# The half turn of a rotary embedding by transfers between SBUF partitions instead of by matmuls

### What is the reference?

```python
SEQ, D_MODEL, HEAD_DIM, N_HEADS_DIFF, DEPTH = 512, 1024, 64, 4, 2

def partial_rotary(t, cos, sin):
    half = ROT_DIM // 2          # ROT_DIM = 16
    t1, t2, rest = t[..., :half], t[..., half:ROT_DIM], t[..., ROT_DIM:]
    return jnp.concatenate([t1 * cos - t2 * sin, t2 * cos + t1 * sin, rest], axis=-1)

for l in range(DEPTH):
    h = rms_norm(x, attn_pre_g[l])
    proj = h @ w_in[l]
    qa, ka, va, qb, kb, vb, f_logit = jnp.split(proj, split_at, axis=-1)
    qa = partial_rotary(qa.reshape(b, s, 2 * N_HEADS_DIFF, HEAD_DIM), cos, sin)
    ka = partial_rotary(ka.reshape(b, s, 2 * N_HEADS_DIFF, HEAD_DIM), cos, sin)
    ...
    oa = diff_attention(qa, ka, va, lam)
    ob = forgetting_attention(qb, kb, vb, log_f)
    x = x + rms_norm(concatenate([oa, ob]) @ w_out[l], attn_post_g[l])
    x = x + rms_norm((silu(h2 @ w_gate[l]) * (h2 @ w_up[l])) @ w_down[l], ffn_post_g[l])
```

### What does the change do?

The rotation matrix leaves the constants, and its 16 products (8 tiles in each of 2 layers) leave TensorE's queue and their banks. For each tile GpSimd's queue issues four transfers of 8 partitions x 512 words from the scratch tile to a tile of zeros, with the halves exchanged; the minus sign moves into the frequencies. The tiles of zeros are the last quarters of the forgetting heads' query and key tiles, which are cleared by GpSimd at the start of each layer. The product with the sines reads the transferred tile from SBUF and stands two steps behind the feature tile instead of one. Step 4's scores still wait for the keys that fill step 1.

```diff
--- before.py
+++ after.py
@@ -59,8 +59,8 @@
 NVEC = _at
 
 
-K_ID, K_ROT, K_TRI, K_MASK, K_FREQ, K_HOT = 0, 128, 256, 768, 896, 897
-NCONST = 897
+K_ID, K_TRI, K_MASK, K_FREQ, K_HOT = 0, 128, 640, 768, 769
+NCONST = 769
 NTABLE = K_HOT + T
 
 
@@ -68,11 +68,6 @@
 
     c = np.zeros((P, NTABLE), np.float32)
     c[:, K_ID:K_ID + P] = np.eye(P)
-    for m in range(P):
-        if m % HD < 8:
-            c[m + 8, K_ROT + m] = -1.0
-        elif m % HD < 16:
-            c[m - 8, K_ROT + m] = 1.0
     k = np.arange(P)[:, None]
     c[:, K_TRI:K_TRI + T] = np.arange(T)[None, :] >= k
     c[:, K_MASK:K_MASK + P] = np.where(np.arange(P)[None, :] > k, NEG, 0.0)
@@ -84,7 +79,7 @@
     freq = (1.0 / np.power(np.float32(500000.0), np.arange(0, 16, 2, dtype=np.float32) / 16)).astype(np.float32)
     for m in range(P):
         if m % HD < 16:
-            c[m, K_FREQ] = freq[m % 8]
+            c[m, K_FREQ] = freq[m % 8] if m % HD >= 8 else -freq[m % 8]
     return c
 
 
@@ -261,6 +256,7 @@
         consts_in, positions_in, vectors_in, vectors_by_scalar_in, rows_in, late_in, gain_in = (
             sem(n) for n in ("consts_arrival", "positions_arrival", "vectors_arrival", "vectors_by_scalar_arrival",
                              "rows_arrival", "second_block_rows_arrival", "gain_row_arrival"))
+        half_turn_in = [sem("queries_half_turn_arrival"), sem("keys_half_turn_arrival")]
         factors_written, factors_in = sem("factor_scratch_io"), sem("factors_arrival")
         strips_written, decay_written, out_stored = sem("bias_scratch_io"), sem("decay_scratch_io"), sem("out_stored")
 
@@ -275,6 +271,7 @@
         V = arena(8192, NT, D)
         FGT, FGX, FGS = (arena(13312 + NT * N_FOX * i, NT * N_FOX) for i in range(3))
         ROPE = [DIAG[:, :, :].rearrange("p t n -> p (t n)"), RTMP[:, :]]
+        HALF_TURN = [QB[:, 3, :], KB[:, 3, :]]
         TURN = [arena(15360 + 512 * i, T) for i in range(3)]
         SILU = [arena(11264 + 512 * i, T) for i in range(2)]
         FULL = [arena(12288 + 512 * i, T) for i in range(2)]
@@ -814,16 +811,8 @@
                 for layer in range(LAYERS):
                     s = f"L{layer}"
 
-                    def rotate(c, m):
-                        out_ap = bank((s, "rot", c, m))
-                        pe.wait_ge(act.done, act[s, "rope", c, m])
-                        e.matmul(out_ap[:, :], CST[:, K_ROT:K_ROT + P], ROPE[0 if c == C_QA else 1], start=True, stop=True
-                                 ).then_inc(done, tick((s, "rot", c, m)))
-
                     feature_tile((s, "qk", C_QA), HT)
                     feature_tile((s, "qk", C_KA), HT)
-                    rotate(C_QA, 0)
-                    rotate(C_KA, 0)
                     for part in VALUE_PARTS:
                         token_tiles((s, "values", part), VALUE_WIDTH[part], HT, ND)
                     out_ap = bank((s, "sums"))
@@ -834,8 +823,6 @@
                     last.then_inc(done, tick((s, "sums")))
 
                     def fill(at):
-                        if at - 1 in FILL_AT and FILL_AT[at - 1][0] in (C_QA, C_KA):
-                            rotate(*FILL_AT[at - 1])
                         if at in FILL_AT:
                             c, m = FILL_AT[at]
                             feature_tile((s, "qk", c + m * P), HT)
@@ -1288,9 +1275,10 @@
 
                     def crossed(c, m):
                         dst, tmp = (QA, ROPE[0]) if c == C_QA else (KA, ROPE[1])
+                        which = 0 if c == C_QA else 1
                         dve.wait_ge(done, dve[s, "straight", c, m])
-                        e.tensor_tensor(tmp, full((s, "rot", c, m))[:, :], SIN[:, :], ALU.mult).then_inc(done, tick())
-                        banks.leave(dve, (s, "rot", c, m))
+                        dve.wait_ge(half_turn_in[which], 64 * (N_DIFF * layer + m + 1))
+                        e.tensor_tensor(tmp, HALF_TURN[which], SIN[:, :], ALU.mult).then_inc(done, tick())
                         settle()
                         e.tensor_tensor(dst[:, m, :], dst[:, m, :], tmp, ALU.add).then_inc(done, tick((s, "qk", c, m)))
 
@@ -1324,8 +1312,8 @@
                     dve.wait_ge(act.done, act[s, "values"])
 
                     def fill(at):
-                        if at - 1 in FILL_AT and FILL_AT[at - 1][0] in (C_QA, C_KA):
-                            crossed(*FILL_AT[at - 1])
+                        if at - 2 in FILL_AT and FILL_AT[at - 2][0] in (C_QA, C_KA):
+                            crossed(*FILL_AT[at - 2])
                         if at in FILL_AT:
                             c, m = FILL_AT[at]
                             splits_for((s, "qk", c + m * P))
@@ -1846,7 +1834,8 @@
                         bank = full((s, "qk", c + m * P))
                         if m > 0:
                             act.wait_ge(dve.done, dve[s, "qk", c, m - 1])
-                        e.activation(ROPE[0 if c == C_QA else 1], bank[:, :], ACT.Copy, scale=SCALE if c == C_QA else 1.0
+                        which = 0 if c == C_QA else 1
+                        e.activation(ROPE[which], bank[:, :], ACT.Copy, scale=SCALE if c == C_QA else 1.0
                                      ).then_inc(done, tick((s, "rope", c, m)))
                         banks.leave(act, (s, "qk", c + m * P))
 
@@ -2186,11 +2175,30 @@
 
                 for layer in range(LAYERS):
                     s = f"L{layer}"
+                    if layer > 0:
+                        pool.wait_ge(pe.done, pe[f"L{layer - 1}", "down", NCHUNK - 1, 1, NT - 1])
+                    for rows in HALF_TURN:
+                        e.memset(rows, 0.0).then_inc(done, tick((s, "half turns cleared")))
+
+                    def half_turn(c, m):
+
+                        which = 0 if c == C_QA else 1
+                        pool.wait_ge(done, pool[s, "half turns cleared"])
+                        pool.wait_ge(act.done, act[s, "rope", c, m])
+                        for r0 in (0, HD):
+                            for to, at in ((0, 8), (8, 0)):
+                                e.dma_start(HALF_TURN[which][r0 + to:r0 + to + 8, :], ROPE[which][r0 + at:r0 + at + 8, :]
+                                            ).then_inc(half_turn_in[which], 16)
+
+                    half_turn(C_QA, 0)
+                    half_turn(C_KA, 0)
                     pool.wait_ge(dve.done, dve[s, "decay"])
                     e.dma_start(decay_dram[layer], NEGC[:, :]).then_inc(decay_written, 16)
                     pool.wait_ge(decay_written, 16 * (layer + 1))
 
                     def fill(at):
+                        if at in FILL_AT and FILL_AT[at][0] in (C_QA, C_KA):
+                            half_turn(*FILL_AT[at])
                         if layer == 0 and at in STRIPS_AT:
                             pool.wait_ge(pe.done, pe[*STEPS[s][0][at].name, "s", 1])
                             strip_rows(STRIPS_AT[at])
```

### What does the profiler show before the change?

How to read it: one execution, slowest core, us unless ns; L and a number is a source line. 1 busy time by engine, 2 the same in 40 slices (tenths; PEclk the granted TensorE clock), 3 DMA queues, 4 the chain that set the end, 5 groups by cost and what they waited for, 6 DMA issues and landing times.

```text
span 2121.1 us, 25763 instructions
## 1 busy us (share of the span) xinstructions
PE 2072.8 (98%) x10471; PEld 1679.3 (79%) x10471; DVE 1036.2 (49%) x1872; ACT 810.8 (38%) x1543; POOL 247.1 (12%) x276
## 2 busy tenths in 40 slices
PE   7999999999999999999999999999999999999998
PEld 6767788888888767788888888878766788888887
DVE  6464454334436364454334436746556445433443
ACT  4355452222234355452222225344456334222222
POOL 2004410000002004310000002000267000000000
PEclk9999999999999999999999999999999999999999
DMA  5433333233322312233233332422321224323321
GB/s 157 119 65 74 97 103 99 96 95 99 94 90 76 100 50 67 81 97 100 95 94 100 95 95 57 114 62 79 87 60 31 85 90 124 100 90 100 100 95 65
DMA packets 269513, 189.42 MB, mean 89 GB/s; under 512 B 18156, under 2 KB 239524, under 8 KB 269396
## 3 DMA queue, kind: packets, MB, share of 16 engines
q1 hardware_dynamic: 264080, 174.28, 28.1%
q0 software_dynamic: 5168, 13.47, 2.6%
q10 hardware_dynamic: 148, 0.04, 0.0%
HBM read 183.53 MB, written 4.23 MB: 89 GB/s over the span
## 4 chain that ended last, share of the span: by engine, by line
PE 92%; DVE 4%; ACT 2%; POOL 1%; issue 1%; DMA 0%; DVEq 0%; ACTq 0%; POOLq 0%
PE bank L635 53%; PE bank L681 9%; PE bank L683 9%; PE bank L682 9%; PE bank L770 3%; PE bank L737 2%; PE bank L756 2%; PE bank L694 1%; PE bank L865 1%; DVE weights_hi_lo L1035 1%; PE bank L867 1%; PE bank L866 1%; ACT arena L1761 1%; PE bank L742 1%; DVE h_features L1073 1%
## 5 line engine op out<-in xcount | busy, mean ns | idle before, releaser
L635 PE MATMUL bank<-h_features,weights_hi_lo 128*128 128x512 f32 (+1 forms) x5088 | 1115.9, 380 | 5.1 <-DVE weights_hi_lo L1035 4.2
L635 PEld LDWEIGHTS bank<-h_features,weights_hi_lo 128*128 128x128 f32 x5088 | 916.8, 189 | 188.7 <-issue 6.4
L1035 DVE TENSOR_TENSOR weights_hi_lo<-weights,weights_hi_lo 128x1024 fp32r<-128x1024 f32 (+2 forms) x337 | 396.5, 1181 | 491.8 <-ACT weights_hi_lo L1702 491.1
L1702 ACT ACTIVATE weights_hi_lo<-weights 128x1024 fp32r<-128x1024 f32 (+2 forms) x337 | 337.8, 1007 | 276.3 <-PE bank L683 250.8
L681 PE MATMUL bank<-weights_hi_lo,hidden 128*128 128x512 f32 x528 | 205.8, 390 | 0.0
L683 PE MATMUL bank<-weights_hi_lo,hidden 128*128 128x512 f32 x528 | 205.4, 389 | 0.0
L682 PE MATMUL bank<-weights_hi_lo,hidden 128*128 128x512 f32 x528 | 205.4, 389 | 0.0
L1818 ACT ACTIVATE arena<-arena 128x512 f32<-128x512 f32 x66 | 41.7, 632 | 269.7 <-DVE arena L1194 269.7
L2173 POOL TENSOR_SCALAR arena<-arena,row_stats 128x256 f32<-128x256 f32 (+5 forms) x140 | 127.6, 924 | 139.6 <-DVE row_stats L1118 63.7
L1194 DVE TENSOR_TENSOR arena<-bank,arena 128x512 f32<-128x512 f32 x66 | 69.5, 1053 | 118.4 <-PE bank L635 110.9
L1821 ACT ACTIVATE hidden<-arena 128x512 fp32r<-128x512 f32 x66 | 41.7, 632 | 218.4 <-DVE arena L1200 218.4
(11 more groups left out here) (354 smaller groups left out, 2122.2 us busy)
## 6 DMA issues: line engine op xcount, KB each, us to landing
weights<-in_w_in_dram SPq DMA_DIRECT2D x78, 512.0 KB, 3.9
weights<-in_w_gate_dram SPq DMA_DIRECT2D x66, 512.0 KB, 3.8
weights<-in_w_up_dram SPq DMA_DIRECT2D x66, 512.0 KB, 3.9
weights<-in_w_down_dram SPq DMA_DIRECT2D x60, 512.0 KB, 3.6
weights<-in_w_out_dram SPq DMA_DIRECT2D x24, 512.0 KB, 3.6
bias_rows<-decay_scratch POOLq DMA_DIRECT2D x16, 256.0 KB, 4.6
weights<-in_w_in_dram SPq DMA_DIRECT2D x13, 256.0 KB, 3.2
weights<-in_w_down_dram SPq DMA_DIRECT2D x12, 256.0 KB, 2.6
```

The lines of the kernel that those rows point to most:

```text
L635: last = e.matmul(out_ap, l, r, start=(j == 0), stop=(j == len(pairs) - 1))
L1035: e.tensor_tensor(pair_view(i, 1), raw_view(i), pair_view(i, 0).bitcast(F32), ALU.subtract).then_inc(done, tick(("split", i)))
L1702: e.activation(pair_view(i, 0), raw_view(i), ACT.Copy).then_inc(done, tick(("hi", i)))
```

### What were the times without the change?

| | |
|---|---|
| median of three runs | 2122.5 us (2121.4 to 2125.35) |
| the profiled execution's own time | 2123.0 us |
| its span | 2121.1 us |
| TensorE matmuls, busy | 2072.8 us, 98% of the span |
| VectorE, busy | 1036.2 us, 49% |
| ScalarE, busy | 810.8 us, 38% |
| GpSimd, busy | 247.1 us, 12% |
| TensorE's share of the chain that ended last | 92% |
| transfers issued by GpSimd's queue (software) | 5168 packets, 13.47 MB, 2.6% of 16 engines |

### What was predicted before the run?

TensorE, 98% busy, was taken to bound the kernel. 4.8 - 1.4 + 0.8 - 0.8 = 3.4 us per layer, 6.8 us for two, less some 2 us, gave 2117.5 us, range 2112 to 2125.

### Faster or slower?

Change in run time: +0.58%.

The changed kernel takes 2135.4 us (median of four runs, 2133.0 to 2137.3), the kernel before 2122.0 us beside it. The medians differ by 13.3 us. The ratio is 1.0058, 95% interval 1.0045 to 1.007, which is 9.5 to 14.9 us: slower, clear of the noise.

What follows compares the result with a forecast made beforehand.

Steps and rivals of the forecast that it cites:

- the keys' path: First filled pair of each layer: copy to rotated keys takes 5.6 us against 4.16, so scores come 1.4 us later.
- the later pairs: Per layer, the second pair gains nearly 0.8 us; the third loses 0.8 us, TensorE waiting for squares behind GpSimd's issues.
- the rotations: 2 + 3 rotations per layer on TensorE, 0.96 us each, are gained whole, their transfers being hidden: 4.8 us.
- taken back 2 us: Some 2 us off the gain for transfers sharing 16 engines with the weights and for VectorE's late weights' splits.
- The other side that it named: Issue and landing 2.5 us longer per tile; each layer's three key tiles delay scores, 15 us in all; slower 0.13.

### Why was the prediction wrong?

The forecast was 2117.5 us, faster; measured were 2135.4 us, slower by 13.3 us.

**The main cause.** A half turn by transfers ends too late for the product to stay one step behind the tile, and in the place two steps behind it falls into the one stretch where TensorE has no tile to fill. Before, VectorE did the queries' product and sum while TensorE worked 5.5 us on the keys' feature tile; now they, the blend and the next maxima stand between the keys' copy and the scores. That path grew from 4.16 to 7.40 us, and TensorE waits 5.0 us there once in each layer. The product moved to two steps behind, with the matmul rotations left in place, made the kernel 17.4 us slower by itself (1.1 us of it are waits for PSUM banks held a step longer); transfers with the product left one step behind made it 19.7 us slower, as VectorE then stood still for landings, up to 4.15 us at once and 23.2 us in all. The changed kernel, transfers and two steps behind, costs 13.3 us with the saving of the 16 rotations already taken off.

**Step that failed: the keys' path was priced by the transfers.** The prediction added the copy, four issues, a landing and the product to 5.6 us and asked whether the scores would come later than that. Those prices were right: four issues took 1.99 us where 2.19 had been taken, the keys' landings of the first filled pair were 1.8 to 2.0 us where 1.8 had been taken. The Trainium skill, page "DMA: Bandwidth & Descriptors", section "Anatomy of one DMA — SWDGE (gpsimd) path", gives about 2.0 us as the fixed part of such a transfer; the trace agrees with 1.9 us for 16 KB. But they were the prices of the wrong queue. The last of the four had landed 1.6 us before VectorE began the keys' product. What had to be added up was VectorE's own queue between the copy and that product. The change puts the queries' product (0.61 and 0.69 us on the chain), the second blend (0.40 us) and the maxima of step 3 with their small operations (some 1.5 us) into it, 3.2 us together, and the scores came 3.24 us later, not 1.4.

**Step that was mis-sized: the later pairs.** At the second pair 0.8 us was to be gained; the distance from the keys' copy to the scores grew instead, from 7.18 us to 8.19, for the same reason. At the third the wait for a head's squares behind the four issues was foreseen, with 0.8 us lost; TensorE waited 2.0 and 2.6 us, and the squares put ahead of the issues gave 4.6 us back in two layers. In all, the third pair of the second layer lost 3.7 us from copy to scores.

**Step that was left out: TensorE's clock.** The waits were priced at their own length. After 5 us in which TensorE was busy for 0.42 us the granted clock was 0.52 and 0.51, the lower of its two levels (1.2 GHz), and the scores and the tile behind took 0.80 and 6.73 us in place of 0.49 and 5.72. Matmuls without use, put into these waits and those for the squares, took the kernel from 13.3 to 8.3 us over the kernel before: about 5 us were the clock's, and the traces show 5.6 us less around these waits. The Trainium skill, page "TensorE: Matmul & The Clock Gate", section "What's actually happening", says that the clock is throttled by default and that activity releases it; by that rule a wait costs more than its length, and the trace agrees: the fillers left the waits' ends where they were, and the clock at 1.00.

**Step that held for the most part: the rotations.** Counted in the second layer between the same instructions of both traces, the start of the layer gained 1.84 us and three further tiles 0.91, 0.86 and 0.87 us, 4.5 us in all, where 4.8 us were forecast. In the first layer the three tiles gained 0.90, 0.82 and 0.87 us, but its start only 0.8 us, 3.4 us in all: TensorE came earlier to a product of the values and waited 0.7 us there for VectorE's split of the weights, a wait that the kernel before doesn't have. The prediction had taken back 2 us for such things. The other three tiles' savings lie inside the waits.

**The other side that it named.** Its slower outcome, 2131 us, has the right direction by another mechanism: transfers 2.5 us longer per tile than the decay's store. The keys' transfers for the three filled pairs landed after 1.8 to 2.7 us. Those of the queries of the first filled pair were the slow ones, 3.4 to 4.1 us in the second layer behind the bias rows' loads, and in the place two steps behind VectorE did not wait for them.

**What stays open.** Between the same instructions of both traces, the stretch with the filled pairs lost 8.0 us in the first layer and 6.7 us in the second, with the gains of the queries' tiles already in it; the starts of the layers gave 0.8 and 1.8 us back. The other 2.3 us of the profiled spans' 14.4 lie in other parts, most of them in the second block, and weren't traced to a cause; the kernel before's own runs differ by more, 2121.4 to 2125.4 us. The three parts (order, squares, clock) overlap, as filling the gap at the squares and removing it spare the same slow matmuls, so their gains don't add up to 13.3 us. Whether VectorE's and ScalarE's work around the first filled pair can be ordered so that the transfers pay was not tried.

### What carries over to other kernels?

When an operation is replaced by one of longer latency, its consumer has to move back, and the consumer's new place has a price of its own: walk the queue of the engine that consumes, item by item, from the last input to what the bottleneck waits for, and see what used to run under the bottleneck's work and no longer does. Issues on an engine's queue also delay the small work behind them (four took 2.0 us, and a wait of 2.0 to 2.6 us came of it). Where a change opens a wait of several us on TensorE, add the slower matmuls behind it to the price.

### What did the runs show of the hardware?

- GpSimd's queue took 0.50 us (497 to 511 ns, 32 issues from one tile; the 32 from the other took 508 ns in the median and 742 at most) to issue a transfer of 8 partitions x 2 KB, hardly less than for a bias row's 256 KB (0.54 us for one).
- Such a transfer landed after 1.8 us at least, 1.9 us in the median and 4.1 us at most. The four issued some 2 us behind four loads of 256 KB landed after 3.4 to 4.1 us; with the product one step behind, VectorE got them 5.5 us after the first issue.
- The clock fell behind a shorter wait as well. After 2.0 us of waiting for the squares, with other small products and waits around it, the granted clock was 0.50 over 2.2 us and four score matmuls took 2.08 us in place of 1.13; with matmuls without use in the wait they took 1.13 again.
